# Where the cached pages stand among the weight loads, and where the recurrence's outputs stand on TensorE, in a hybrid decoder step on eight cores

### What does this kernel compute?

```python
def _layer(h, pos, h0_re, h0_im, ckv_past, krope_past, p):
    h = h + 0.5 * _swiglu(_rms(h, p['g_ffn1']), ...)
    mix, ... = _mixer(_rms(h, p['g_mix']), pos, h0_re, h0_im, ckv_past, krope_past, p)
    h = h + mix
    h = h + 0.5 * _swiglu(_rms(h, p['g_ffn2']), ...)

def _mixer(u, ...):
    a_in, c_q, c_kv, k_r, g_a, g_b = jnp.split(u @ p['w_in'], SPLITS, axis=-1)
    ys, hT_re, hT_im = _s5(a_in, ...)          # y = Re(C h) + D u: the recurrence's outputs
    z = jax.nn.gelu(ys)
    y_a = (z * jax.nn.sigmoid(z @ p['w_glu'] + p['b_glu'])) @ p['w_a_out']
    q = jnp.einsum('blc,chd->blhd', _rms(c_q, p['g_q']), p['w_uq'])
    q_lat = jnp.einsum('blhd,chd->blhc', q_nope, p['w_uk'])
    o_lat = attention of q_lat, q_rope over ckv, krope (prompt), or over the cached pages and the new rows (sample)
    o = jnp.einsum('blhc,chd->blhd', o_lat, p['w_uv'])
    merged = jax.nn.sigmoid(g_a) * y_a + jax.nn.sigmoid(g_b) * (o @ p['w_b_out'])
    return merged @ p['w_out'], ...
```

### What was edited?

Six of the eight page loads stand elsewhere in the order of issue, and the wait for the normed latents goes with load 4, as the load of the cached rotary keys does. On TensorE the second half of the query projection (cq1) stands between the first and the second group of the recurrence's outputs, and half a gate piece more between the later ones. On VectorE the low part of g0 is made ahead of `sum_in(3)`.

```diff
--- before.py
+++ after.py
@@ -89,7 +89,7 @@
 
 
 
-PAGES_AT = {"cq1": 2, "q1": 3, "g3": 0, "g4": 1, "g5": 4, "ukt": 5, "a0": 6, "a1": 7}
+PAGES_AT = {"cq1": 2, "q1": 3, "g3": 0, "ukt": 1, "a1": 4, "g6": 5, "g7": 6, "uv": 7}
 LOADS = len(PAGES_AT)
 MORE_RING, MORE_PLACES = "o0", "b1"
 
@@ -463,11 +463,10 @@
                     sp.wait_ge(S.bwd_done, UC)
                 if v == 4:
                     sp.wait_ge(S.y_pe, UC)
-                if v == LOADS - 1:
                     sp.wait_ge(S.kvn_done, LC)
                 w = slice(n * (v % UNITS), n * (v % UNITS + 1))
                 load((kk, vv)[v // UNITS][:, w, :], kv_here[:, v // UNITS, w, :], sem["kk_in%d" % v] if v < UNITS else S.vv_in)
-                if v == LOADS - 1:
+                if v == 4:
                     load(kr[:, :, :], kr_here, S.kr_in)
             if PIECES[i] == "g4":
                 sp.wait_ge(S.trig_done, 1)
@@ -1226,8 +1225,8 @@
         scan(2)
         backward(2)
         sum_out(2)
+        lo("g0")
         sum_in(3)
-        lo("g0")
         scan(3)
         backward(3)
         sum_out(3)
@@ -1581,10 +1580,8 @@
 
         pe.wait_ge(S.evac, S_END - 1)
         pe.wait_ge(S.xo_done, 2)
-        for i in range(2):
-            projected("cq%d" % i, bank(6)[0:T, 0:Q_LORA], xo_hi, xo_lo, 4 * i, KC)
-            if i == 0:
-                column_sums(N_KV, (S.fwd_done, UC))
+        projected("cq0", bank(6)[0:T, 0:Q_LORA], xo_hi, xo_lo, 0, KC)
+        column_sums(N_KV, (S.fwd_done, UC))
 
 
         def gate_piece(n, of=range(HALVES)):
@@ -1620,13 +1617,14 @@
             ins.then_inc(S.y_pe, 1)
 
         outputs(0)
+        projected("cq1", bank(6)[0:T, 0:Q_LORA], xo_hi, xo_lo, 4, KC)
         outputs(1)
         gate_piece(0)
         rotated_keys()
+        gate_piece(1, of=[0])
         outputs(2)
-        gate_piece(1, of=[0])
+        gate_piece(1, of=[1])
         outputs(3)
-        gate_piece(1, of=[1])
         pe.wait_ge(S.cqn_done, 1)
         for c in range(QC):
             ins = nc.tensor.transpose(e[:, 2, c * T:(c + 1) * T], cqn[0:T, c * P:(c + 1) * P], ident[0:T, 0:T])
```

### What does the profiler show before the change?

The page is one execution under the profiler, slowest core; times in us unless marked ns, Lnnn a source line. Parts: engine busy times, 40 slices in busy tenths (PEclk is TensorE's granted clock), DMA queues, the critical chain, the costliest instruction groups (busy, mean ns, idle before and its releaser), DMA issues. The chain is left out here.

```text
span 693.8 us, 12178 instructions; the slowest of 8 cores (687.1 to 693.8 us)
## 1 busy us (share of the span) xinstructions
PE 652.5 (94%) x5134; PEld 566.6 (82%) x5134; DVE 401.2 (58%) x559; ACT 291.4 (42%) x442; POOL 197.7 (29%) x240
## 2 busy tenths in 40 slices
PE   3999999999998999899999999997959989999996
PEld 3999999999998999899999999984744556555553
DVE  3833366333389533245433566999634467888886
ACT  4532242232321222221222466925333355977774
POOL 0022109966675165639413140030000000000000
PEclk9999999999999999999999999998988999999999
DMA  8632233369953369533321254049999269999990
GB/s 242 194 117 77 70 98 109 107 194 249 298 170 122 95 209 250 157 112 101 112 77 46 75 147 145 1 134 323 339 314 299 109 224 318 323 329 342 342 342 17
DMA packets 36894, 127.14 MB, mean 183 GB/s; under 512 B 5340, under 2 KB 14044, under 8 KB 29352
## 3 DMA queue, kind: packets, MB, share of 16 engines
q1 hardware_dynamic: 33288, 115.31, 52.7%
q0 software_dynamic: 2816, 8.92, 4.9%
q10 hardware_dynamic: 736, 2.15, 1.1%
HBM read 117.05 MB, written 9.30 MB: 182 GB/s over the span
## 5 line engine op out<-in xcount | busy, mean ns | idle before, releaser
L944 DVE TENSOR_TENSOR w_lo<-raw,w_hi 128x1024 fp32r<-128x1024 f32 (+2 forms) x81 | 93.6, 1156 | 176.1 <-ACT w_hi L502 160.7
L1439 PE MATMUL d<-x_hi,w_hi 128*128 128x260 f32 x784 | 160.6, 286 | 13.1 <-DVE w_lo L1055 9.0
L1439 PE MATMUL d<-x_hi,w_lo 128*128 128x260 f32 x784 | 159.6, 285 | 0.7 <-issue 0.7
L1439 PE MATMUL d<-x_lo,w_hi 128*128 128x260 f32 x784 | 159.4, 285 | 0.5 <-issue 0.5
L502 ACT CAST w_hi<-raw 128x1024 fp32r<-128x1024 f32 (+2 forms) x82 | 77.1, 940 | 157.3 <-PE d L1439 152.7
L1197 DVE TENSOR_TENSOR p_lo<-ring,p_hi 128x1024 fp32r<-128x1024 f32 (+1 forms) x102 | 119.7, 1218 | 28.0 <-ACT p_hi L634 27.8
L1439 PEld LDWEIGHTS d<-x_hi,w_hi 128*128 128x128 f32 x784 | 122.4, 191 | 13.7 <-DVE w_lo L1055 9.0
L1439 PEld LDWEIGHTS d<-x_hi,w_lo 128*128 128x128 f32 x784 | 122.7, 191 | 0.9 <-issue 0.9
L1439 PEld LDWEIGHTS d<-x_lo,w_hi 128*128 128x128 f32 x784 | 122.2, 191 | 1.3 <-issue 1.3
L634 ACT CAST p_hi<-ring 128x1024 fp32r<-128x1024 f32 (+1 forms) x102 | 99.8, 1039 | 33.5 <-DMA ring<-w_g 15.2
L1439 PE MATMUL d<-hid_hi,w_hi 128*128 128x260 f32 x352 | 71.9, 286 | 3.2 <-DVE w_lo L944 2.7
(11 more groups left out here) (350 smaller groups left out, 882.4 us busy)
## 6 DMA issues: line engine op xcount, KB each, us to landing
ring<-w_gu SPq DMA_DIRECT2D x22, 1024.0 KB, 10.5
raw<-w_gu SPq DMA_DIRECT2D x43, 512.0 KB
ring<-w_d SPq DMA_DIRECT2D x11, 1024.0 KB, 11.0
raw<-w_d SPq DMA_DIRECT2D x24, 384.0 KB
kv_here<-stage SPq DMA_DIRECT2D x32, 256.0 KB, 3.0
ring<-w_g SPq DMA_DIRECT2D x8, 1024.0 KB, 13.8
kk<-kv_here SPq DMA_DIRECT2D x4, 1024.0 KB, 16.2
vv<-kv_here SPq DMA_DIRECT2D x4, 1024.0 KB, 20.9
```

The costliest lines, as they stand in the source:

```text
L944: nc.vector.tensor_tensor(w_lo[:, s % 2, 0:n, :], raw[:, s % NRAW, 0:n, :], w_hi[:, s % 2, 0:n, :].bitcast(FP), ALU.subtract).then_inc(S.l ...
L1439: ins = mm(out[:, b, :], w[:, pos, k, :], x[:, k, b * HALF:(b + 1) * HALF], start=k == 0 and x is xh and w is w_hi, stop=k == nk - 1 and w ...
```

### How fast was the old version?

| | |
|---|---|
| median of 3 executions | 697.16 us (696.86 to 714.19) |
| profiled execution | 695.57 us |
| its span, slowest core (3) | 693.8 us |
| spans of the eight cores | 687.1 to 693.8 us |
| TensorE busy | 652.5 us (94%) |
| VectorE busy | 401.2 us (58%) |
| ScalarE busy | 291.4 us (42%) |
| DMA moved | 127.14 MB, mean 183 GB/s |
| chain that ended last | PE 31%, DVE 6%, DMA 3%, of it DMA ring<-w_a 3% |

### Did it help?

Change in run time: -1.1%.

The kernel with the change took 691.09 us (median of 4 runs, 690.50 to 706.28); the kernel before, run on the same chip beside it, had a median of 698.73 us. The ratio is 0.9893, 95% interval 0.9866 to 0.9920: faster by 1.1%, some 7.5 us. The medians hold one slow execution of each kernel (714.19 us and 706.28 us); the ratio leaves them out.

What follows compares the result with a forecast made beforehand. The prediction took the shared DMA stream of weights and cached pages to bound the kernel from 457 us. Waits of 6.4 us plus 2.5 us of clock, say 9 us, gave 688.5 us, range 682 to 694.

Steps and rivals of the forecast that it cites:

- the clock: In window 516:540, which ran at 0.83: with a0 and a1 ready at once, 2 to 3 us gained.
- What bounds the stretch: From 457 us later weights and cached pages share one DMA stream, which sets when TensorE may go on.
- The size of it: Load of a0: two 1 MiB pages fewer ahead, at 327 GB/s, land it 6.4 us earlier; ukt gains as much.
- The waits that go: TensorE's waits for ukt (2.3 us) and the latent queries (4.1 us), 6.4 us together, go.
- The hole inside the recurrence's outputs: TensorE's 5.19 us gap without visible cause is likely shortened; most of that becomes slack against the stream.
- Carried to the end: After a0: three pushed-back values pages still land before use in 540:556 (DMA 79 GB/s), so the whole later part moves forward.
- The feared way: Late pages behind g6, g7 and uv delay cache attention or later pieces, the hole only moves; end at 701 us.

### Why was the prediction right, and which term missed?

The prediction said faster, 688.5 us with a range of 682 to 694 us. It came to 691.09 us. The gain was forecast at 9 us and is 7.5 us by the ratio, 5.6 to 9.4 us by its interval, so the time alone does not tell which term was off; the traces do. The stream as the limit and its size were right, and one term, the clock, was not to be had.

- **What bounds the stretch: right, and the main cause.** The claim was that the stream of weights and cached pages, and not TensorE, sets when a0 is ready. The main cause of the gain is that two pages of 1 MiB fewer are moved ahead of a0. With the new page order alone the kernel took 689.59 us against 697.06 us (ratio 0.9886); with the new order on TensorE alone it took 696.46 us (ratio 0.9998). But the stream sets the time only down to a floor that the prediction did not name. With the page order alone seven of eight cores no longer waited for a0, and with only three pages ahead of it none did; there TensorE's way to its first matmul of a0 took 51.9 and 51.7 us from the issue of g0's load (the first gate piece), with the whole change 52.2 us, before 58.6 us.
- **The size of it: near.** Two pages at 327 GB/s were put at 6.4 us. Measured from the issue of g0's load, a0's first half is split 6.5 us earlier (54.3 to 47.8 us, mean of eight cores) and the end comes 6.5 us earlier (232.0 to 225.5 us). With the page order alone, the same two pages gave 7.8 us at a0 and 6.7 us at the end. Kernels with 5.5 and 3 MiB ahead of a0 in place of 6 and 4 gave 230.1 and 224.9 us. The rate is what the windows show, 314 to 327 GB/s at a DMA share of 1.00. The Trainium skill, "HBM Reference", section "Specifications (TRN2)", puts the share of one core of a pair at about 358 GB/s; these windows lie under it, with all eight cores streaming.
- **The waits that go: nearly right.** Both waits, 6.4 us on the slowest core, were to go. The one for ukt (2.3 us) went; the one for the latent queries fell from 4.1 to 1.7 us on the slowest core, and 1.8 us for ScalarE ahead of the transposes of the key latents came instead. In the mean of eight cores the wait for ukt went from 1.7 us to nothing, that for the latent queries from 4.0 to 1.8 us, and that for ScalarE from nothing to 0.9 us. On two of the eight cores the wait for the latent queries was gone.
- **The hole inside the recurrence's outputs: right.** It was to be shortened and to become slack. It went from 5.6 to 3.8 us in the mean. Alone it brought nothing (ratio 0.9998): ukt was issued 2.1 us earlier after g0 and a0 came in 0.7 us earlier. With the page order alone the hole stayed at 5.7 us, 6.4 us on the slowest core, and the kernel was as fast as with both parts. So the new order on TensorE has no share in the gain that these runs can show.
- **The clock: wrong, and this is the term that missed.** "With a0 and a1 ready at once I take 2 to 3 us from there" (from the granted clock of 0.83 in 516:540). Some 4 us of that window were TensorE's wait for a0, counted already, and of a0's matmuls some eight ran at 0.43 us where later ones take 0.23 us, so 1.6 us at most were to be had there. They were not had: from the first matmul of a0 to the first of a1, over the scores, it is 16.61 us before (520.52 to 537.13 us) and 16.73 us after (515.42 to 532.15 us), and 16.7 us in both in the mean of eight cores. a0's first matmuls still come after idle time (1.7 us, before 4.1 us) and still take 0.43 us: they run at 1.2 GHz, the lower level of the clock, as before. Even with three pages ahead of a0, where no wait for it is left but a gap of 1.0 us is, the stretch takes 16.5 us. The window's clock did rise to 0.93: the stretch at the lower level ends 5 us earlier, and by the clocks of the two windows from 495 to 540 us (0.95 and 0.83 before, 0.91 and 0.93 after) it is some 3 us shorter, an estimate. What is shorter lies ahead of a0's first matmul. There TensorE's busy time from g0 on fell from 46.5 to 45.0 us in the mean, at a granted clock of 0.88 before and 0.93 after, but on six of the eight cores a0 was still waited for behind it, so it does not add to what a0's earlier landing gives. Without this term the sum is 6.4 us, and 697.16 less 6.4 is 690.8 us, beside 691.09 us measured; that they agree so closely is in part luck, as the interval is 3.8 us wide.
- **Carried to the end: right.** What TensorE's first matmul of a0 gained (58.6 to 52.2 us after g0's issue) came out at the end in full: from there to the end it is 173.4 us before and after in the mean, and the pages that were pushed back landed in the lull of 540:556 us (79 GB/s before, 230 after), ahead of their use. The feared way, late values pages that hold up the attention over the cache, did not occur: no wait for them is in the trace.

### What carries over to other kernels?

When loads with different deadlines share one saturated stream, count the bytes that stand ahead of the first load that is waited for: each MiB moved behind it gave 3 to 4 us here at about 320 GB/s, one for one at the end of the kernel, until TensorE no longer waited for it; with one MiB less still, a0 came in 2.4 us earlier and the end moved by 0.6 us. A shorter gap on the compute engine inside such a stretch mostly turned into waits further on (of 2.4 us some 0.6 us was left); look for it, but do not add it to the sum. A low mean clock in a window is not time to be had back: ask whether the idle time ahead of the slow matmuls will really go.

### What was not expected of the hardware?

- The hole of some 5 us comes inside the second group of outputs on every core of every kernel, and always at the same instruction: 62 of the 64 matmuls of the group's second part are done, then nothing for which the profile's waits show a cause, then the last two. It is 5.2 to 6.3 us before, 2.0 to 4.7 us in the four kernels with the groups apart, and 4.6 to 6.4 us with the page order alone. The mean values of the six kernels part by the order on TensorE (3.1 to 3.8 us against 5.6 to 5.7 us) and not by the pages. The matmuls right behind it took 0.43 us, later ones 0.23 us. One thing in the traces fits it. The profile's page has a DMA queue for instructions, 40 packets of 16 KB:

```profile
q8 instruction: 40, 0.66, 0.4%
```

  TensorE's 5134 matmuls and 5134 weight loads are 257 to each of these packets. In all 48 traces (six kernels, eight cores) one such packet ends 0.8 to 1.6 us before TensorE goes on behind the hole; on core 3 before it runs from 472.08 to 473.00 us, in the hole from 469.12 to 474.31 us. So TensorE was most likely short of instructions there: 96 of these matmuls take some 1.1 us, so that nothing else in the stretch uses instructions up as fast. That is argued from the traces; no kernel here tests it.
- The part behind g0's issue varied by 2 to 4 us from core to core in one execution (229.8 to 233.8 us before), and the issue itself by 4 to 8 us. So the slowest core is mostly the one that entered late, and spans of single cores of two kernels must not be subtracted without this.
